# Head groups that make their scores twice, keys on partitions the second time, and modulation products on ScalarE

**Profile.** One profiled execution on the slowest core, in us unless ns is written; L12 is line 12 of the kernel. 1 busy time (PEld: TensorE's weight loads), 2 busy tenths in 40 slices (PEclk: granted clock), 3 DMA queues, 4 the chain that ended last, 5 costly groups with the idle time before them and its releaser, 6 DMA issues.

```text
span 1176.4 us, 16722 instructions
## 1 busy us (share of the span) xinstructions
PE 1114.9 (95%) x5745; PEld 908.1 (77%) x5745; DVE 935.4 (80%) x1430; ACT 581.5 (49%) x1007; POOL 288.0 (24%) x329
## 2 busy tenths in 40 slices
PE   7899999889878899998899999999999999999998
PEld 7787888767656677876688888878888878888886
DVE  0679988787988664469999999999999875868776
ACT  1662356865646775555443434343534444444442
POOL 2200111134464000002545544555520020000010
PEclk9999999998999899999999999999999999999999
DMA  9422556629999315222445353545342375354354
GB/s 365 163 80 73 119 107 118 151 48 257 255 243 270 93 55 178 91 77 84 147 140 180 125 181 128 178 134 178 116 152 74 123 260 196 107 118 133 99 132 109
DMA packets 103089, 171.74 MB, mean 146 GB/s; under 512 B 9323, under 2 KB 62691, under 8 KB 102005
## 3 DMA queue, kind: packets, MB, share of 16 engines
q1 hardware_dynamic: 83540, 106.79, 27.6%
q0 software_dynamic: 19488, 64.17, 22.5%
HBM read 113.26 MB, written 30.41 MB: 122 GB/s over the span
## 4 chain that ended last, share of the span: by engine, by line
PE 42%; DVE 12%; issue 5%; ACT 4%; DVEq 0%; ACTq 0%
PE ps L1711 19%; PE ps L1761 6%; PE ps L1763 6%; PE ps L1762 6%; PE ps L1676 5%; DVE y L2127 2%; DVE w_op L2028 2%; DVE w_raw L2046 1%; DVE y L2123 1%; ACT y L1920 1%; ACT w_op L1832 1%; DVE u L2116 1%; DVE s_sum L2046 1%; ACT h_second L1825 0%; PE ps L1687 0%
## 5 line engine op out<-in xcount | busy, mean ns | idle before, releaser
L1711 PE MATMUL ps<-t_op,w_op 128*128 128x512 f32 x1056 | 247.7, 390 | 3.8 <-DVE cv L2116 2.1
L1711 PEld LDWEIGHTS ps<-t_op,w_op 128*128 128x128 f32 x1056 | 197.5, 188 | 48.1 <-issue 4.9
L1711 PE MATMUL ps<-hx,w_op 128*128 128x512 f32 x792 | 189.5, 392 | 8.8 <-DVE u L2116 6.1
L1711 PEld LDWEIGHTS ps<-hx,w_op 128*128 128x128 f32 x792 | 149.1, 189 | 42.1 <-DVE u L2116 6.2
L1832 ACT ACTIVATE w_op<-w_raw 128x512 fp32r<-128x512 f32 x132 | 79.9, 623 | 195.0 <-DVE w_raw L2046 191.1
L1761 PE MATMUL ps<-dnh,ah 128*128 128x512 f32 x308 | 120.1, 390 | 1.6 <-DVE dnl L2134 1.6
L1763 PE MATMUL ps<-dnh,al 128*128 128x512 f32 x308 | 119.8, 389 | 0.0
L1762 PE MATMUL ps<-dnl,ah 128*128 128x512 f32 x308 | 119.8, 389 | 0.0
L2028 DVE TENSOR_TENSOR w_op<-w_raw,w_op 128x512 fp32r<-128x512 f32 x132 | 101.5, 783 | 10.1 <-ACT w_op L1832 8.5
L1940 ACT ACTIVATE ah<-hid 128x512 fp32r<-128x512 f32 x77 | 48.6, 632 | 116.8 <-PE ps L1763 112.7
L2134 DVE TENSOR_TENSOR al<-hid,ah 128x512 fp32r<-128x512 f32 x77 | 53.2, 691 | 46.3 <-ACT ah L1940 45.8
(11 more groups left out here) (294 smaller groups left out, 2369.4 us busy)
## 6 DMA issues: line engine op xcount, KB each, us to landing
w_raw<-in_w_up SPq DMA_DIRECT2D x44, 512.0 KB, 5.0
wm<-in_w_mod SPq DMA_DIRECT2D x32, 512.0 KB, 6.2
sums<-wm POOLq DMA_DIRECT2D x32, 512.0 KB, 8.4
wd<-in_w_down POOLq DMA_DIRECT2D x44, 256.0 KB, 3.3
w_down_sums<-wd POOLq DMA_DIRECT2D x44, 256.0 KB, 2.8
dn_raw<-w_down_sums SPq DMA_DIRECT2D x44, 256.0 KB, 2.6
hid_scratch<-hid SPq DMA_DIRECT2D x20, 512.0 KB, 4.3
hid<-hid_scratch POOLq DMA_DIRECT2D x20, 512.0 KB, 5.4
```

The source lines that it names most:

```text
L1711: last = pe.matmul(bank_of(p, s), w_op[p][w][:, k, :], rows_of(p, k, v), start=(start and k == 0 and w == 0 and v == 0), stop=(k == KH - 1 ...
```

**Old kernel.**

| | before |
|---|---|
| time, median of 3 (range) | 1178.93 us (1176.92 to 1184.31) |
| profiled execution: own time / span | 1178.23 us / 1176.4 us |
| mean granted TensorE clock | 0.988 |
| busy: PE, PEld | 1114.9 us, 908.1 us |
| busy: DVE, ACT, POOL | 935.4 us, 581.5 us, 288.0 us |
| projection of q, k, v (146 to 234 us): busy PE, DVE, ACT | 84.06, 72.63, 58.22 us |
| head groups, 270 to 330 us: busy PE, DVE, ACT, POOL | 53.37, 53.57, 37.60, 29.34 us |

**Task.**

```python
# 8 query heads, 2 key/value heads (4 query heads each), head size 64; 1024 latent and 256 context tokens
def one_block(args):                 # a block of 128 queries: all context keys, and three blocks of latent keys
    i, qb = args
    ...
    s_loc = jnp.einsum("bqhgd,bkhd->bhgqk", qb, kb).astype(jnp.float32) * scale
    s_loc = jnp.where(valid, s_loc, NEG_INF)
    s_ctx = jnp.einsum("bqhgd,bkhd->bhgqk", qb, k_ctx).astype(jnp.float32) * scale
    p = jax.nn.softmax(jnp.concatenate([sink_col, s_ctx, s_loc], axis=-1), axis=-1)
    o = (jnp.einsum("bhgqk,bkhd->bqhgd", p[..., 1:1 + n_ctx], v_ctx)
         + jnp.einsum("bhgqk,bkhd->bqhgd", p[..., 1 + n_ctx:], vb))
...
mod = jax.nn.silu(c) @ w_mod[l] + b_mod[l]      # six vectors; sections 2 to 5 are made beside the head groups
h = modulate(rms_norm(x, norm_mix_w[l]), sh1, sc1)
q, k, v, glu_in = ...                           # h @ w_in; RMS norm and rotation of q and k
attn_out = windowed_gqa_with_context(q, k, v, k_ctx, v_ctx, sink)
u = jax.nn.silu(layer_norm(depthwise_conv(ga * jax.nn.sigmoid(gb)), ...))
x = x + g1 * (jnp.concatenate([attn_out, u], axis=-1) @ w_out[l])
...                                             # then the gated MLP, over half of the time
```

**Modification.** Scores of a head are still made with queries on partitions, but from the high part of k alone, and only their maxima are used. Each item makes the scores of its four heads again in one bank, keys on partitions, with both parts of k; a product of ones with a diagonal of the negated maxima (`shift`) subtracts them, and ScalarE's exponential writes the turned probabilities at once. The turns and the copy are gone. The denominators come from a product of ones with the probabilities, of the same shape as the value product, and VectorE takes the reciprocal of 128x256. q is multiplied by its root before it is split (8 operations of VectorE). Values run two items behind. The 32 products with the silu of c go from GpSimd (`tensor_scalar`) to ScalarE (`activation`), two or three to a group from group 1 on; the sums are cleared from the end of the projection on. Some buffers lie elsewhere.

```diff
-                pool.wait_ge(qkT_out, len(items))
+                pool.wait_ge(qkv_mm, NK)
                 for a in range(NW):
                     pool.memset(sums[a][:], 0.0).then_inc(const_done, 1)
                 muls = 0
                 for k in range(KT):
                     for a in range(NW):
-                        pool.wait_ge(wm2_in[a], 16 * (k + 1))
-                        pool.tensor_scalar(wm2[:, a, :], wm2[:, a, :], nat[:, k, 0:1], 1.0, ALU.mult, ALU.mult).then_inc(mod_mul, 1)
                         muls += 1
...
-                        pe.wait_ge(exp_done, hh - 1)
+                        pe.wait_ge(max_done, hh - 1)
                     if hh == 0:
                         drained(slot_user[0])
                     if hh == GQ + 1:
                         drained(slot_user[1])
                     pe.wait_ge(qkT_out, items_upto[kts[-1] + 1])
                     q = hx[:, GQ * g + hl, 0, i * P:(i + 1) * P]
-                    kl = [hx[:, 2 * g + v, 1, :] for v in range(2)]
+                    kh = hx[:, 2 * g, 1, :]
                     lat = (kts[2] - CT) * P
-                    pe.matmul(ps[:, b, 0:CTX], q, kTc[:, g, 0, :], start=True, stop=False)
-                    pe.matmul(ps[:, b, 0:CTX], q, kTc[:, g, 1, :], start=False, stop=True)
-                    o = ps[:, b, CTX:CTX + 2 * P]
-                    pe.matmul(o, q, kl[0][:, lat:lat + 2 * P], start=True, stop=False)
-                    last = pe.matmul(o, q, kl[1][:, lat:lat + 2 * P], start=False, stop=False)
+                    pe.matmul(ps[:, b, 0:CTX], q, kTc[:, g, 0, :], start=True, stop=True)
+                    last = pe.matmul(ps[:, b, CTX:CTX + 2 * P], q, kh[:, lat:lat + 2 * P], start=True, stop=False)
                     if i > 0:
                         last = pe.matmul(ps[:, b, CTX:CTX + P], identr[:], mask_prev[:], start=False, stop=True)
                     else:
                         last = pe.matmul(ps[:, b, CTX + P:CTX + 2 * P], identr[:], mask_next[:], start=False, stop=True)
                     if 0 < i < TT - 1:
                         o = ps[:, b + 1, 0:P]
-                        pe.matmul(o, q, kl[0][:, lat + 2 * P:lat + 3 * P], start=True, stop=False)
-                        pe.matmul(o, q, kl[1][:, lat + 2 * P:lat + 3 * P], start=False, stop=False)
+                        pe.matmul(o, q, kh[:, lat + 2 * P:lat + 3 * P], start=True, stop=False)
                         last = pe.matmul(o, identr[:], mask_next[:], start=False, stop=True)
                     last.then_inc(qk_mm, 1)
...
-                def turn(n, j):
-                    it = first_item[n] + j
-                    if j == 0:
-                        pe.wait_ge(exp_done, GQ * (n + 1))
+                def turned_scores(n, j):
+                    i, g, kts = head_steps(n)
+                    it, kt = first_item[n] + j, kts[j]
                     if it == 0:
                         pe.wait_ge(qkT_out, IN_GROUPS - 1)
                     if it == 1:
@@ -723,45 +717,55 @@
                     if it == 2:
                         pe.wait_ge(q_mul, TT)
                     if it >= 2:
-                        pe.wait_ge(pt_out, it - 1)
-                    for hl in range(GQ):
-                        last = pe.transpose(ps[:, pt_bank(it), hl * P:(hl + 1) * P], probs(n)[:, hl, j * P:(j + 1) * P], ident[:])
-                    last.then_inc(pt_T, 1)
-
-                def values(n, j):
+                        pe.wait_ge(exp_done, it - 1)
+                    o = ps[:, st_bank(it), :].rearrange("p (h q) -> p h q", h=GQ)
+                    q = hx[:, GQ * g:GQ * (g + 1), 0, i * P:(i + 1) * P]
+                    for v in range(2):
+                        if kt < CT:
+                            k_ = kTc[:, g, v, kt * P:(kt + 1) * P]
+                        else:
+                            k_ = hx[:, 2 * g + v, 1, (kt - CT) * P:(kt - CT + 1) * P]
+                        pe.matmul(o, k_, q, start=(v == 0), stop=False)
+                    if kt >= CT and kt - CT != i:
+                        mask = mask_prev if kt - CT < i else mask_next
+                        pe.matmul(o, mask[:], identr[:].unsqueeze(1).to_broadcast([P, GQ, P]), start=False, stop=False)
+                    if j == 0:
+                        pe.wait_ge(shift_done, n + 1)
+                    pe.matmul(o, onesr[:], shift[:, n % 2], start=False, stop=True).then_inc(st_mm, 1)
+
+                def values(it):
+                    n, j = item_of[it]
                     i, g, kts = head_steps(n)
-                    it = first_item[n] + j
+                    b = out_bank(n)
                     if j == 0 and n:
-                        pe.wait_ge(o_norm, n)
+                        pe.wait_ge(o_norm, n if out_bank(n - 1) == b else n - 1)
                     if j == 0 and n == 0:
                         pe.wait_ge(qkT_out, IN_GROUPS)
-                    pe.wait_ge(pt_out, it + 1)
-                    for a in range(2):
-                        last = pe.matmul(ps[a * HD:(a + 1) * HD, 6, 0:2 * P], vraw[:, kts[j], g, :],
-                                         pt[:, it % NPT, :].rearrange("p (r a q) -> p a r q", r=2, a=2)[:, a],
-                                         start=(j == 0), stop=(j == len(kts) - 1), skip_group_check=True)
+                    if j == 0 and b == 7:
+                        pe.wait_ge(qkT_out, len(items))
+                    pe.wait_ge(exp_done, it + 1)
+                    first, end = (j == 0), (j == len(kts) - 1)
+                    if end:
+                        pe.wait_ge(sexp_done, n + 1)
+                        for hl in range(GQ):
+                            r, a = divmod(hl, 2)
+                            pe.matmul(ps[a * HD:(a + 1) * HD, b, (2 + r) * P:(3 + r) * P], st[n % 2][:, 3, hl:hl + 1].to_broadcast([P, HD]), ident[:],
+                                      start=False, stop=False, skip_group_check=True)
+                    probs = pt[:, it % NPT, :].rearrange("p (r a q) -> p a r q", r=2, a=2)
+                    for c_, w in enumerate((vraw[:, kts[j], g, :], ones[:, 0:HD])):
+                        for a in range(2):
+                            last = pe.matmul(ps[a * HD:(a + 1) * HD, b, 2 * c_ * P:2 * (c_ + 1) * P], w, probs[:, a],
+                                             start=first and c_ == 0, stop=end, skip_group_check=True)
                     last.then_inc(pv_mm, 1)
-                def spread(n):
-                    pe.wait_ge(den_done, 2 * n + 2)
-                    if n < 2:
-                        pe.wait_ge(qkT_out, IN_GROUPS + 3 * (n + 1))
-                    bank_read(n)
-                    for hl in range(GQ):
-                        r, a = divmod(hl, 2)
-                        last = pe.matmul(ps[a * HD:(a + 1) * HD, 7, r * P:(r + 1) * P], st[n % 2][:, 2, hl:hl + 1].to_broadcast([P, HD]), ident[:],
-                                         start=(r == 0), stop=True, skip_group_check=True)
-                    last.then_inc(r_mm, 1)
...
-                        turn(n, j)
+                        turned_scores(n, j)
                         if n < 2 and j < 3:
                             turn_qk(turned)
                             turned += 1
                         beside(n, j)
-                        if j == OUT_AT(n):
-                            spread(n)
-                        if j:
-                            values(n, j - 1)
-                    values(n, m - 1)
+                        if first_item[n] + j >= LAG:
+                            values(first_item[n] + j - LAG)
+                for it in range(len(item_of) - LAG, len(item_of)):
+                    values(it)
...
-                    act.wait_ge(q_rot, 2 * (m - CT) + 1)
+                    act.wait_ge(q_scaled, m - CT + 1)
...
-                def exps(n, hl):
-                    hh = GQ * n + hl
-                    w = P * len(key_tiles(n // NG))
-                    act.wait_ge(negm_done, hh + 1)
-                    if hl == 0 and n >= 2:
-                        act.wait_ge(pt_T, first_item[n - 1])
-                    act.activation(probs(n)[:, hl, 0:w], score_ap(hh, w), ACT.Exp, scale=msq[:, CT + n // NG, GQ * (n % NG) + hl:GQ * (n % NG) + hl + 1],
-                                   bias=st[n % 2][:, 1, hl:hl + 1], accum_out=st[n % 2][:, 2, hl:hl + 1]).then_inc(exp_done, 1)
+                multiplied = [0]
+                MOD_AT = ((1, 2), (0, 2, 3))
+
+                def exps(it):
+                    act.wait_ge(st_mm, it + 1)
+                    if it >= NPT:
+                        act.wait_ge(pv_mm, it - NPT + 1)
+                    act.activation(pt[:, it % NPT, :], ps[:, st_bank(it), :], ACT.Exp).then_inc(exp_done, 1)
+
+                def mod_product():
+                    k, a = divmod(multiplied[0], NW)
+                    act.wait_ge(wm2_in[a], 16 * (k + 1))
+                    act.activation(wm2[:, a, :], wm2[:, a, :], ACT.Copy, scale=nat[:, k, 0:1]).then_inc(mod_mul, 1)
```

(151 more changed lines are left out.)

**Outcome.** New time over old: 1.0201, so slower.

The changed kernel takes 1202.99 us (median of 4 runs, 1199.79 to 1204.88), beside 1177.93 us before (median of 4 runs, one more than in the table of before): a ratio of 1.0201, 95% interval 1.0155 to 1.0248. It is slower, by 25 us; whether by more or by less than 2% the interval leaves open.

A forecast was written before the change was run, and what follows sets the result against it. The prediction took TensorE to bound the head groups: 44 us more work, less 26 us of filled waiting and 4 us from entry and clock, gives +14 us, so 1192 us, range 1174 to 1208 us.

The forecast's parts named there:

- the side: Whole kernel: slower by over 1% with chance 0.50, within 1% 0.32, faster by over 1% 0.18.
- the place: The change acts in the sixteen head groups, 180.5 us from first to last end; nothing behind that stage changes.
- What bounds it: Head groups: after the change the stage is bounded by TensorE, for +14 us in all.
- the forecast's 44: TensorE, head groups: added 45, 55 and 7 us, removed 42 and 21 us; work grows by about 44 us.
- The sizes of TensorE's terms: TensorE, 76 items: denominators 45 us, turned scores and shift 55, masks 7 added; turns 42, score sets 21 removed.
- A pair of value-sized products: TensorE, denominators of each item: a second such pair at 0.59 us, 76 times, adds 45 us.
- The turned scores and the shift of one item: TensorE, each item: 0.72 us, 76 times, adds 55 us.
- A middle group was estimated to need 10.2 us before: TensorE, five-item group before: 9.5 us, about 10.2 with denominator spreading and side products; some 1.8 of 12.0 us is waiting.
- nearly all of the present waiting, 16 x 1.8 = 29 us, can be filled, about 26 us of it: Sixteen head groups: TensorE's waits, ending on ScalarE and VectorE, can take added work, giving back about 26 us.
- 4 us more from the entry and the clock: Entry to the head-group stage and the full-speed TensorE clock: may give back 4 us more.
- VectorE is freed: Head groups: VectorE is freed of GpSimd's multiplications, helping the waiting to be filled; no separate size given.
- The products on ScalarE: Head groups: ScalarE loses exponentials over 640 columns and gains 32 products; two items of lag hide the exponentials.

**Why the prediction was right on the side and the place, and too small in the sum.**

The forecast was 1192 us, a slowdown of 13 us, in a range of 1174 to 1208 us; the kernel took 1202.99 us, 25 us more than before.

**What bounds it: right.** The forecast said that the head groups would be bounded by TensorE, whose work grows by about 44 us, mostly by the products of ones that make the denominators. That is the main cause of the measured slowdown, and it is shown: without 60 of the 76 pairs of those products the changed kernel took 1175.39 us, 27.6 us less, and its middle groups (3 to 9 of 0 to 15) came 10.97 us apart in place of 12.69. In the changed kernel TensorE is busy for 12.00 of 12 us in these groups, and taking 1.33 us per group from VectorE left them at 12.69 us. TensorE's busy time rose by 42.6 us (1114.9 to 1157.5 us), near the forecast's 44.

**The sizes of TensorE's terms: wrong one by one, near in the sum.** A pair of value-sized products was taken at 0.59 us; it measured 0.48 to 0.53 us by its neighbours, and 0.43 us by what taking four of them out of a middle group saved. The turned scores and the shift of one item (one tile of 128 keys, four heads) were taken at 0.72 us and measured 0.83 us. A middle group was estimated to need 10.2 us before, and with a sixteenth of the 44 us it would need 13.0 us; it measured 12.69 us. That the sum came out near is in part luck.

**The step that failed: "nearly all of the present waiting, 16 x 1.8 = 29 us, can be filled, about 26 us of it", and 4 us more from the entry and the clock.** Of these 30 us only 17.5 came: the part of the span in which TensorE was idle fell from 61.5 to 44.0 us, and 42.6 - 17.5 is the 25.1 us by which the span grew. The waiting was read from the mean distance of the groups and spread evenly over sixteen. From the output of the first group to that of the last TensorE was idle for 23 us in the kernel before, not for 29. In groups 2 to 9 it was idle for 15.6 us, and that was filled to 0.5 us: they went from 98.1 to 102.4 us, only 4.2 us more for 19 us of work. In groups 10 to 15 nearly nothing was filled: TensorE's idle time went from 6.9 to 6.1 us, and the stretch from 71.1 to 83.1 us. Between 378 and 402 us of the changed kernel TensorE was busy for 20.3 of 24 us, at a granted clock of 0.86, so part of the time at 1.2 GHz. From the start of the span to the output of group 1 it took 9.0 us more, with TensorE's idle time 18.2 us before and 17.3 us after, where the entry and the clock were to give 4 us back.

**"VectorE is freed": missed a term, and with it the reason why the waits stayed.** GpSimd's products did lengthen VectorE's taps (1020 ns on average for 513 columns in the head groups, 747 ns after). But the forecast held no reciprocal of 128x256, and it took 1.76 us in each group, 28 us in all. That is more than VectorE got back, which was about 10 us (busy for 960.4 us in the new groups with the products on GpSimd, for 950.3 us with them on ScalarE); its busy time rose from 935.4 to 950.3 us. In the middle groups that cost nothing. Where the outputs share one bank of the accumulator memory, the next group's values wait for reciprocal and product: with a copy of 0.42 us in its place the kernel took 1192.94 us, 10 us less. 8 us of them came in groups 10 to 15, where TensorE's idle time fell to 1.4 us. So most of the missing 12 us is this, and the kernel with the copy took what was forecast for the kernel with the reciprocal. That it is worth 7.3 us still without the products of ones (1175.39 to 1168.08 us) says that the two costs are nearly separate. A page bears on it: the Trainium skill, VectorE: DVE Perf Modes, in "First, the fixed hardware budget", says that a reciprocal runs as an iterative divide with a repeat count of 8. The trace agrees that it is dearer than a product: 1758 ns against 424 ns for one of the same shape, 4.1 times as long.

**The products on ScalarE: right that they are harmless here, for a reason the forecast gave only in part.** With the new head groups kept and the products back on GpSimd the kernel took 1205.62 us, 2.6 us more, with overlapping intervals. But put into the kernel before by themselves they made it 1202.34 us, and 1188.31 us when they begin one group later and no load is late, beside 1178 to 1179 us. There ScalarE's exponentials and copies are in the chain of every group (TensorE's value products waited 32.8 and 23.2 us for the copies, 16.8 us before); in the new form an item is one exponential with two items of lag, and ScalarE waits 107 us for TensorE. So the costs of the parts don't add: the head groups alone cost 28 us, the products alone 25 us (9 us of them without the late load), and the whole change 25 us.

What stays open: how much of the 9.0 us ahead of group 2 is VectorE's scaling of q during the projection, whose last product comes 2.4 us later than before; no run took it out. The waits for the norm of the convolution in groups 10 to 12 were not taken apart either; what is known is that 5.8 of the 8 us that the copy gave back in groups 10 to 15 came in groups 11 and 12.

**What to carry to other kernels.**

Moving work from waits on ScalarE and VectorE to TensorE pays only up to the idle time that TensorE has in those very groups; read that time group by group, in the trace's gaps and not from a mean distance. And waiting is filled only where the change brings no new wait: here 15 of 15.6 us were filled in groups 2 to 9, where the outputs mostly take turns on two banks, and 1 of 7 us in groups 10 to 15, where one bank holds them all. Price each new instruction on each engine by its kind, not only by its shape: a reciprocal is not a copy, and it belongs on the narrow operand (128x4 here before) as long as it can. An operation that costs nothing behind a lag of two items can cost 9 us where the same engine is in the chain, so test the halves of a change in the form that each will live in.

**What the runs showed of the hardware that was not expected.**

VectorE's reciprocal over 128x256 from the accumulator memory took 1758 ns, and over 128x4 in SBUF before 178 ns: 6.3 ns for each further column if the place of the operand makes no difference, which no run shows. A product of 128x256 took 424 ns.

Where one fp32r product of 512 columns followed another, it started 0.23 us after it (304.49 to 304.72), but the first fp32 product behind the shift followed 0.32 us after it (302.58 to 302.90), and the fp32 pairs of 256 columns into two halves of the partitions cost 0.43 to 0.53 us by their neighbours: what a product costs depended on what stood beside it.

VectorE's instructions with two operands in SBUF were longer while GpSimd multiplied 128x1024 (on average 1020 ns for 513 columns with it, 747 ns without, in the head groups; single ones up to 2294 ns). In the old head groups the ones of 1024 columns took 1369 and 1279 ns, but in the new ones 1278 ns even beside GpSimd's products, and those of 513 columns 936 ns on average; no run shows what sets how much they lose. The Trainium skill, GPSIMD Engine Reference, in "1. Specifications", has the two share their SBUF interfaces, with contention for VectorE's instructions that have two SBUF inputs; the trace agrees, by the 1020 and 747 ns.
